# Embedding product of a decoder kernel on unsplit float32 weights and input, with the place of its high part given to the expert weights

## The chip, the cores and the metric

The kernel runs on one core of one Trainium2 chip. The metric is the device time of one execution in microseconds, as a median over runs. All rows below come from one profiled execution of the kernel before.

## What is computed

Four decoder layers on 256 tokens of width 1024, all in float32. A layer mixes tokens (layers 0 and 3 by a gated convolution, layer 1 by retention, layer 2 by a gated spatial product), normalises, sends each token to 2 of 16 experts, normalises again and adds a gated embedding. The embedding product `p[i] @ ple_w_proj[i]`, 256 x 256 by 256 x 1024, is what the change touches.

```python
for i in range(DEPTH):
    ...                                   # mixer, gives mix
    x = _layer_norm(ALPHA * x + mix, ln_g[i, 0], ln_b[i, 0])
    ffn = _moe(x, router_w, router_b, moe_w_gate[i], moe_w_up[i], moe_w_down[i])
    x = _layer_norm(ALPHA * x + ffn, ln_g[i, 1], ln_b[i, 1])
    emb = p[i] @ ple_w_proj[i]
    gate = jax.nn.sigmoid(x @ ple_w_gate[i] + ple_b_gate[i])
    x = x + gate * emb
```

## The kernel before

All weights but the experts' come in slots of 128 x 2048 float32, 1 MB each, in one numbered order: a layer's mixer slots, one slot for the embedding product (its number is `starts[L][1]`, called n here), four for the gate. They are loaded by SyncE's queue (SP) into a ring of six `raw` places. Each slot is then split for a product in reduced float32 (`fp32r`): ScalarE copies the high part into one of four `high` places (`w_hi`, `split_slot` at line 1180), VectorE writes the rest over the raw place (`w_lo`, `rest` at line 1467), and TensorE adds three partial products, high by high, low by high, high by low (`product`, lines 569 to 571). The tokens are two tiles of 128 rows, t = 0 and 1. The first four gate slots of tile 0 are the exception: line 713 multiplies them unsplit in float32 straight from the raw place.

The embedding product stands in `route`, between the mixer and the experts. Its input `p` is transposed by TensorE in the layer's first group and split too (`pT`, ScalarE's copy and VectorE's rest). `embed(t, i)` issues 12 partial products per tile. In layers 0 and 3 the 12 of tile 0 come in a row ahead of eight filling matmuls (`keep_running`, line 586) and the transposes of x's tile 1 (line 580). In layers 1 and 2 they alternate with the router's narrow products (`logit`, line 887, 16 columns). Two of tile 1 stand ahead of the router's products of tile 1, and ten behind them, while VectorE chooses the experts (lines 1754 to 1801).

Then come the experts: 96 slots of 1 MB per layer, each read once (line 962). For them `expert_places` (line 70) gives out every place that is free: the six raw places, the four high places, work memory and some others, in a ring. `wait_place` says what a first load into a place waits for: a raw or high place waits for the count `weights_used`, the number of slots that TensorE is done with. SP issues the loads in one order, so a load that waits holds up all behind it. A place that is in the ring is loaded again when TensorE has used its slot; the high places leave the ring one by one from the middle of the stage on, since results are kept there.

Of the kernel before, what the change touches and what calls it, by code (L numbers as in the profile page):

```python
# [5 lines left out]
P = 128  # L6
D = 1024
# [15 lines left out]
RING = 6  # L23
# [46 lines left out]
def expert_places():  # L70

    starts, out = slot_starts(), []
    for layer in range(DEPTH):
# [4 lines left out]
        early, late = {0: (work, []), 1: (work[2:], work[:2]), 2: (work[:3], work[3:])}[layer % 3]  # L78
        ring = [("bias", 0), *early, raw[5], raw[4], raw[3], high[3], raw[2], high[2], raw[1], high[1], *late, ("norm", 0),
                raw[0], high[0], ("x", 0)]  # L80
        n_first = len(ring) + 2
# [71 lines left out]
def build(nc, A, out):  # L153
# [9 lines left out]
    with ctx:  # L163
# [32 lines left out]
        x_whole = xg[:, 0, :, :]  # L196
        emb, emb_r = arena("emb", EMB, T, D), arena("emb_r", EMB, T * D, dt=FR)
        ln_par = arena("ln_par", NORM, 2, D)
# [94 lines left out]
        p_in = emb[:, 1, 0:T * PLE].rearrange("p (t n) -> p t n", t=T)  # L293
        pT = [emb_r[:, D + 512 * i:D + 512 * (i + 1)].rearrange("p (j n) -> p j n", j=2) for i in (1, 0)]

# [4 lines left out]
        xt_hi = sem("xt_hi")  # L300
        pt_hi, y_hi, y_ready = sem("pt_hi"), sem("y_hi"), sem("y_ready")
        oT_hi = sem("oT_hi")
# [50 lines left out]
        def wait_over(eng, L, engine, step, r, p):  # L353
# [3 lines left out]
            eng.wait_ge(over[L][engine], n * PAIRS * r + n * p + OVER[engine].index(step) + 1)  # L357

        places, load_order = zip(*expert_places())
        def expert_slot(L, k):  # L360
# [4 lines left out]
        def expert_arrivals(L, k):  # L365

            place = places[L][k]
            return 16 * (sum(places[i].count(place) for i in range(L)) + places[L][:k + 1].count(place))

        def last_use(L, place):  # L370
# [41 lines left out]
        def _(sp):  # L412
# [11 lines left out]
            def wait_place(L, k):  # L424
# [7 lines left out]
                elif kind == "high":  # L432
                    sp.wait_ge(weights_used, n - (n - i) % HIGH + 1)
                elif kind == "bias":
# [119 lines left out]
        def _(pe):  # L554
# [7 lines left out]
            def slot(n):  # L562

                pe.wait_ge(lo_ready, n + 1)
                return quarters(n)
# [312 lines left out]
            def route(L):  # L878
# [11 lines left out]
                def embed(t, i):  # L890

                    c, j, k = i // 6, i // 3 % 2, i % 3
                    w = quarters(n_emb)
                    a, b = third_of[k]
                    last = mm(psum[:, 2 * t + c, :], tiled(pT)[a][:, j, t, :], w[b][:, 2 * j + c, :],
                              start=i % 6 == 0, stop=i % 6 == 5)
                    if i == 11:
                        last.then_inc(*((weights_used, 1) if t else (emb_in_psum, 1)))

                pe.wait_ge(rw_ready, 1)  # L900
                pe.wait_ge(lo_ready, n_emb + 1)
                if L % 3 == 0:
                    for i in range(12):
                        embed(0, i)
                    keep_running(8, 7)
                    transpose_tile(k, 1)
                for i in range(24):
                    if i % 12 == 0:
                        turned_quad(k, 0, i // 12)
                    if L % 3 and i % 2 == 0:  # L910
                        embed(0, i // 2)
                    logit(0, i)
                if L % 3:
                    transpose_tile(k, 1)
                pe.wait_ge(mix_read, L + 1)
                for i in range(2):
                    embed(1, i)
                for q in range(2):
# [7 lines left out]
                last.then_inc(logits_done, 1)  # L926
                for i in range(2, 12):
                    embed(1, i)
# [242 lines left out]
        def _(act):  # L1171
# [19 lines left out]
            def split_behind(used):  # L1191

                while split[0] < min(used + HIGH, stop[0]):
                    split_slot(split[0])
                    split[0] += 1
# [17 lines left out]
            def first_group(L, save):  # L1213

                n = starts[L][0]
                split_behind(n)
                save_tile(3 * L, 1)
                act.wait_ge(pt_in_psum, L + 1)
                copy(pT[0], psum[:, 2, :].rearrange("p (j n) -> p j n", j=2)).then_inc(pt_hi, 1)
# [226 lines left out]
        def _(dve):  # L1446
# [32 lines left out]
            def split_slot(n):  # L1479

                dve.wait_ge(hi_ready, n + 1)
                for L in range(DEPTH):
                    i = n - starts[L][2] - 0
                    if 0 <= i < WHOLE:
                        wait_whole(L, i)
                rest(w_lo[:, n % RING, :], raw[:, n % RING, :], w_hi[:, n % HIGH, :]).then_inc(lo_ready, 1)

            def split_behind(used):

                while split[0] < min(used + HIGH, stop[0]):  # L1490
                    split_slot(split[0])
                    split[0] += 1
# [39 lines left out]
            def first_group(L):  # L1532
# [454 lines left out]
```

## Time and profile before

| What | Value |
|---|---|
| median of 3 runs | 1696.86 us (1693.86 to 1698.3) |
| span of the profiled execution | 1691.1 us |
| TensorE (PE) busy | 1649.8 us, 98% |
| VectorE (DVE) busy | 704.2 us, 42% |
| ScalarE (ACT) busy | 466.6 us, 28% |
| read from memory | 532.07 MB, 315 GB/s over the span |

The span runs from the first to the last instruction; the median of the runs lies 5.8 us above it. Ends of matmuls are modelled, so a busy TensorE is not TensorE at its peak. Idle time in brackets behind a row is the time in which the engine waited, and after the arrow stands what released it. One float32 matmul leaves two records for TensorE, one `fp32r` matmul leaves one.

### The profile page before, as it was taken

How to read it: one execution, taken by the hardware profiler on the slowest of the kernel's cores; microseconds unless marked ns; L12 is line 12 of the kernel's file. 1: busy time of each engine (PE TensorE's matmuls, PEld its weight loads, DVE VectorE, ACT ScalarE, POOL GpSimd, SP SyncE). 2: the span in 40 equal slices, each digit the busy share in tenths (PEclk: the TensorE clock that was granted, in tenths of full speed). 3: DMA queues.
4: the chain of work that ended last, by engine and by line, in shares of the span. 5: the costliest groups of instructions: out<-in, count | busy, mean ns of one | idle time of the engine just before them, and what ended most of it. 6: DMA issues, size and time to landing. Idle time of an engine off the chain costs nothing.

```text
span 1691.1 us, 18070 instructions
## 1 busy us (share of the span) xinstructions
PE 1649.8 (98%) x7628; PEld 971.2 (57%) x7628; DVE 704.2 (42%) x1036; ACT 466.6 (28%) x550; POOL 46.8 (3%) x47
## 2 busy tenths in 40 slices
PE   7999999999999999999999999999999999999998
PEld 6874433368777844333588777634334887443335
DVE  4572111184657721111757755511115657211117
ACT  4531111144443311110444442211102552111112
POOL 0000000100000000001010000000010000000010
PEclk9999999999999999999999999999999999999999
DMA  7499999955443899999544445999997549999992
GB/s 288 171 376 352 422 421 421 419 228 198 153 172 110 350 421 421 421 421 420 228 167 189 172 174 225 415 421 421 422 420 313 205 181 371 359 423 420 421 421 90
DMA packets 75146, 534.43 MB, mean 316 GB/s; under 512 B 8976, under 2 KB 9136, under 8 KB 10544
## 3 DMA queue, kind: packets, MB, share of 16 engines
q1 hardware_dynamic: 73728, 530.95, 77.4%
q0 software_dynamic: 1328, 2.21, 0.4%
q8 instruction: 65, 1.06, 0.3%
q14 instruction: 25, 0.20, 0.0%
HBM read 532.07 MB, written 1.05 MB: 315 GB/s over the span
## 4 chain that ended last, share of the span: by engine, by line
PE 81%; DVE 9%; DMA 6%; ACT 2%; issue 1%; SPq 0%; DVEq 0%; ACTq 0%
PE psum L962 36%; PE psum L569 9%; PE psum L571 9%; PE psum L570 9%; PE psum L954 4%; DMA expert_work<-in_experts 4%; PE psum L972 4%; PE psum L713 3%; DVE w_lo L1467 3%; PE psum L580 3%; DMA x<-in_experts 1%; PE psum L887 1%; ACT w_hi L1175 1%; DVE work_r L1467 1%; PE psum L1027 1%
## 5 line engine op out<-in xcount | busy, mean ns | idle before, releaser
L1467 DVE TENSOR_TENSOR w_lo<-raw,w_hi 128x2048 fp32r<-128x2048 f32 x120 | 271.2, 2287 | 157.7 <-ACT w_hi L1175 152.5
L569 PE MATMUL psum<-w_hi,xT_hi 128*128 128x512 f32 x640 | 255.4, 399 | 7.2 <-DVE w_lo L1467 6.4
L571 PE MATMUL psum<-w_hi,xT_lo 128*128 128x512 f32 x640 | 250.3, 391 | 0.0
L570 PE MATMUL psum<-w_lo,xT_hi 128*128 128x512 f32 x640 | 250.2, 391 | 0.0
L1175 ACT ACTIVATE w_hi<-raw 128x2048 fp32r<-128x2048 f32 x120 | 224.4, 1909 | 87.0 <-PE psum L571 83.0
L1175 ACT ACTIVATE work<-psum 128x512 f32<-128x512 f32 x152 | 89.4, 598 | 395.8 <-PE psum L571 206.8
L962 PE MATMUL psum<-raw,xg 128*64 128x512 f32 x728 | 171.8, 598 | 0.0
L569 PEld LDWEIGHTS psum<-w_hi,xT_hi 128*128 128x128 f32 x640 | 120.8, 189 | 37.1 <-issue 7.4
L570 PEld LDWEIGHTS psum<-w_lo,xT_hi 128*128 128x128 f32 x640 | 121.0, 189 | 25.8 <-issue 1.2
L571 PEld LDWEIGHTS psum<-w_hi,xT_lo 128*128 128x128 f32 x640 | 120.7, 189 | 25.8
L962 PE MATMUL psum<-expert_work,xg 128*64 128x512 f32 x520 | 122.7, 598 | 0.0
L1175 ACT ACTIVATE xg<-psum 128x512 f32<-128x512 f32 x72 | 42.6, 597 | 256.2 <-PE psum L954 225.3
L1467 DVE TENSOR_TENSOR work_r<-psum,work_r 128x512 fp32r<-128x512 f32 x52 | 34.5, 687 | 176.0 <-ACT work_r L1175 176.0
L962 PE MATMUL psum<-raw,work 128*64 128x512 f32 x424 | 98.4, 593 | 2.2 <-DMA raw<-in_experts 2.2
L962 PEld LDWEIGHTS psum<-raw,xg 128*64 128x64 f32 x728 | 48.3, 136 | 86.2 <-issue 83.5
L569 PE MATMUL psum<-w_hi,work_r 128*128 128x512 f32 x224 | 89.4, 399 | 8.6 <-DVE work_r L1467 7.5
L571 PE MATMUL psum<-w_hi,work_r 128*128 128x512 f32 x224 | 87.7, 391 | 0.0
L570 PE MATMUL psum<-w_lo,work_r 128*128 128x512 f32 x224 | 87.6, 391 | 0.0
L954 PEld LDWEIGHTS psum<-work_r 128*128 128x128 f32 x512 | 66.1, 189 | 33.9 <-issue 29.2
L954 PE MATMUL psum<-work_r 128*128 128x256 f32 x512 | 74.7, 290 | 2.7 <-DVE work_r L1801 2.7
L1467 DVE TENSOR_TENSOR w_hi<-psum,w_hi 128x512 fp32r<-128x512 f32 x24 | 16.6, 691 | 138.1 <-ACT w_hi L1175 138.1
L1833 DVE TENSOR_REDUCE cg<-psum 128x1 f32<-128x256 f32 x32 | 13.6, 424 | 145.0 <-PE psum L1027 145.0
(172 smaller groups left out, 1743.0 us busy)
## 6 DMA issues: line engine op xcount, KB each, us to landing
raw<-in_experts SPq DMA_DIRECT2D x144, 1024.0 KB, 15.1
raw<-in_slots SPq DMA_DIRECT2D x120, 1024.0 KB, 4.9
expert_work<-in_experts SPq DMA_DIRECT2D x104, 1024.0 KB, 15.7
expert_high<-in_experts SPq DMA_DIRECT2D x60, 1024.0 KB, 13.0
expert_bias<-in_experts SPq DMA_DIRECT2D x24, 1024.0 KB, 13.8
x<-in_experts SPq DMA_DIRECT2D x24, 1024.0 KB, 17.3
expert_norm<-in_experts SPq DMA_DIRECT2D x20, 1024.0 KB, 15.4
expert_y<-in_experts SPq DMA_DIRECT2D x4, 1024.0 KB, 15.3
```

What stands on the lines that cost most here:

```text
L569: mm(out, lhs[0], rhs[0], start=start, stop=False)
L570: mm(out, lhs[0], rhs[1], start=False, stop=False)
L571: return mm(out, lhs[1], rhs[0], start=False, stop=stop)
L580: last = nc.tensor.transpose(psum[:, bank, i * P:(i + 1) * P], c, ident[:, :])
L713: last = mm(bank, x_whole[:, 2 * at + j, 0:P], w[:, 2 * j + c, :], start=start, stop=stop)
L887: return mm(psum[:, 4, t * NE:(t + 1) * NE], xT[a][:, j, t * P:(t + 1) * P], rw_split[b][:, j, :], start=i == 0, stop=i == 23)
L954: last = mm(psum[:, bank, j * SEQ:(j + 1) * SEQ], x_split[a][:, t, chunk], pick[:, t, Q * SEQ:(Q + 1) * SEQ], start=t + a == 0, stop=t + a ...
L962: last = mm(psum[columns(e), bank, :], lhs(j, e), w[:, 2 * j + e, :], start=start and j == 0, stop=stop and j == 1)
L972: last = mm(psum[:, bank0 + 2 * t + c, :], where[:, t * P:(t + 1) * P], what[i][:, c * NB:(c + 1) * NB], start=start and i == 0, stop=stop ...
L1027: last = nc.tensor.transpose(psum[:, 7, t * P:(t + 1) * P], pw[:, t, :], ident[:, :])
L1175: return nc.scalar.activation(dst, src, func)
L1467: return tt(lo, whole, hi.bitcast(F), ALU.subtract)
```

## The change

The embedding slot is no longer split. `embed` takes the raw place and the unsplit transpose of `p`, both in float32: four products per tile in place of twelve. ScalarE's and VectorE's split loops pass over the slot, the rest of `pT` goes, and TensorE waits for the slot's landing, not for its split. The high place that the slot would have used (number n mod 4, `high[0]`) has its last user four slots earlier, so its wait is for slot n - 4 now, and in the ring it moves from the last but one turn to the turn behind `raw[4]`.

```diff
-        ring = [("bias", 0), *early, raw[5], raw[4], raw[3], high[3], raw[2], high[2], raw[1], high[1], *late, ("norm", 0),
-                raw[0], high[0], ("x", 0)]
+        ring = [("bias", 0), *early, raw[5], raw[4], high[0], raw[3], high[3], raw[2], high[2], raw[1], high[1], *late, ("norm", 0),
+                raw[0], ("x", 0)]
...
-        pT = [emb_r[:, D + 512 * i:D + 512 * (i + 1)].rearrange("p (j n) -> p j n", j=2) for i in (1, 0)]
+        pT = emb[:, 1, 512:1024].rearrange("p (j n) -> p j n", j=2)
...
-                    sp.wait_ge(weights_used, n - (n - i) % HIGH + 1)
+                    sp.wait_ge(weights_used, n - 1 - (n - 1 - i) % HIGH + 1)
...
-                    c, j, k = i // 6, i // 3 % 2, i % 3
-                    w = quarters(n_emb)
-                    a, b = third_of[k]
-                    last = mm(psum[:, 2 * t + c, :], tiled(pT)[a][:, j, t, :], w[b][:, 2 * j + c, :],
-                              start=i % 6 == 0, stop=i % 6 == 5)
-                    if i == 11:
+                    c, j = divmod(i, 2)
+                    last = mm(psum[:, 2 * t + c, :], pT[:, j, t * P:(t + 1) * P], whole[:, 2 * j + c, :],
+                              start=j == 0, stop=j == 1)
+                    if i == 3:
...
-                pe.wait_ge(lo_ready, n_emb + 1)
+                pe.wait_ge(slot_full[n_emb % RING], 16 * (n_emb // RING + 1))
+                whole = quarters_of(raw[:, n_emb % RING, :])
...
-                    if L % 3 and i % 2 == 0:
-                        embed(0, i // 2)
+                    if L % 3 and i % 6 == 0:
+                        embed(0, i // 6)
...
-                    split_slot(split[0])
+                    if split[0] not in whole_slots:
+                        split_slot(split[0])
...
-                dve.wait_ge(pt_hi, L + 1)
-                rest(pT[1], psum[:, 2, :].rearrange("p (j n) -> p j n", j=2), pT[0]).then_inc(pt_ready, 1)
```

On SP, in layer 0, behind the last mixer and embedding slots, the queue before holds these loads (`raw` and `expert_high` are the ring places of the slots, `expert_xg` is the place that waits for the router's scores):

```order
L468 DMA raw<-in_experts 128x2048 x3
L468 DMA expert_high<-in_experts 128x2048
L468 DMA raw<-in_experts 128x2048
L468 DMA expert_high<-in_experts 128x2048
L468 DMA raw<-in_experts 128x2048
L468 DMA expert_high<-in_experts 128x2048
L468 DMA expert_y<-in_experts 128x2048
L468 DMA expert_norm<-in_experts 128x2048
L468 DMA expert_xg<-in_experts 128x2048
L468 DMA raw<-in_experts 128x2048
L468 DMA expert_high<-in_experts 128x2048
L468 DMA x<-in_experts 128x2048
```

and now these:

```order
L473 DMA raw<-in_experts 128x2048 x2
L473 DMA expert_high<-in_experts 128x2048
L473 DMA raw<-in_experts 128x2048
L473 DMA expert_high<-in_experts 128x2048
L473 DMA raw<-in_experts 128x2048
L473 DMA expert_high<-in_experts 128x2048
L473 DMA raw<-in_experts 128x2048
L473 DMA expert_high<-in_experts 128x2048
L473 DMA expert_y<-in_experts 128x2048
L473 DMA expert_norm<-in_experts 128x2048
L473 DMA expert_xg<-in_experts 128x2048
L473 DMA raw<-in_experts 128x2048
```

The last `expert_high` load, which stood behind the embedding product, stands third now, ahead of ten others.

On VectorE, in layer 0, between the layer norm of tile 0 (the first row below is its last operation) and the row addition and statistics of tile 1, before:

```order
L1560 SCALAR_TENSOR_TENSOR x<-x,nrstd,ln_par 128x512 x2
L1467 TENSOR_TENSOR w_lo<-raw,w_hi 128x2048
L1503 SCALAR_TENSOR_TENSOR x<-x,psum 128x512
L1504 BN_STATS stats<-x 128x6
L1503 SCALAR_TENSOR_TENSOR x<-x,psum 128x512
L1504 BN_STATS stats<-x 128x6
```

and now:

```order
L1563 SCALAR_TENSOR_TENSOR x<-x,nrstd,ln_par 128x512 x2
L1508 SCALAR_TENSOR_TENSOR x<-x,psum 128x512
L1509 BN_STATS stats<-x 128x6
L1508 SCALAR_TENSOR_TENSOR x<-x,psum 128x512
L1509 BN_STATS stats<-x 128x6
```

The rest of the embedding slot is gone from between them.

On TensorE, in layer 1, behind the mixer's last products, the embedding products of tile 0 (`emb_r` or `emb` on the right) among the router's (`rw_hi`, `rw_lo`), the first half before:

```order
L895 MATMUL psum<-w_hi,emb_r 128x512
L887 MATMUL psum<-rw_hi,xT_hi 128x16 x2
L895 MATMUL psum<-w_lo,emb_r 128x512
L887 MATMUL psum<-rw_hi,xT_hi 128x16 x2
L895 MATMUL psum<-w_hi,emb_r 128x512
L887 MATMUL psum<-rw_lo,xT_hi 128x16 x2
L895 MATMUL psum<-w_hi,emb_r 128x512
L887 MATMUL psum<-rw_lo,xT_hi 128x16 x2
```

and now:

```order
L898 MATMUL psum<-raw,emb 128x512
L892 MATMUL psum<-rw_hi,xT_hi 128x16 x4
L892 MATMUL psum<-rw_lo,xT_hi 128x16 x2
L898 MATMUL psum<-raw,emb 128x512
L892 MATMUL psum<-rw_lo,xT_hi 128x16 x2
L892 MATMUL psum<-rw_hi,xT_lo 128x16 x4
```

Where two narrow products stood between two wide ones, six do now.

## Rows read from the trace of the kernel before

**Rows 1.** Page, busy us of each engine (share of the span) and instructions

```profile
PE 1649.8 (98%) x7628; PEld 971.2 (57%) x7628; DVE 704.2 (42%) x1036; ACT 466.6 (28%) x550; POOL 46.8 (3%) x47
```

**Rows 2.** Stretches: us, busy PE, PEld, DVE, ACT, POOL, clock, DMA share, GB/s

```profile
144.00:172.00 28.00, 28.00 (x140) 11.78 (x138) 4.60 (x8) 4.18 (x7) 0.00 (x0) 1.00 0.96 360
176.00:324.00 148.00, 148.00 (x706) 56.81 (x707) 22.79 (x42) 18.51 (x31) 4.93 (x5) 1.00 1.01 421
576.00:800.00 224.00, 219.35 (x1070) 95.09 (x1068) 49.05 (x105) 33.99 (x57) 4.95 (x5) 0.99 1.01 421
```

**Rows 3.** Waits of TensorE, whole run: us in total, times, longest us

```profile
PE psum L962 <- DMA raw<-in_experts: 2.2, 5, 0.7
PE psum L962 <- DMA expert_high<-in_experts: 1.8, 1, 1.8
PE psum L962 <- DMA expert_work<-in_experts: 1.8, 4, 0.5
...
PE psum L962 <- DMA x<-in_experts: 0.5, 1, 0.5
```

**Rows 4.** Waits of TensorE, layer 1's expert stage, 594 to 820 us

```profile
PE psum L962 <- DMA raw<-in_experts: 1.5, 3, 0.7
```

**Rows 5.** Chain that ended last, layer 0: start us, us, what

```profile
315.32 22.93 DMA x<-in_experts
...
349.17 6.87 PE psum L713 x16
```

**Rows 6.** Timeline, TensorE, layer 0: start us, us, engine, line, operation

```profile
109.64 1.03 PE L580 MATMUL psum<-const,x 128*128 128x128 f32 x8
110.43 0.48 PE L895 MATMUL psum<-w_hi,emb_r 128*128 128x512 f32 x1
...
113.25 1.90 PE L586 MATMUL psum<-const 128*128 128x512 bf16 x8
116.31 1.32 PE L580 MATMUL psum<-const,x 128*128 128x128 f32 x8 [1.15 <-DVE x L1560]
...
126.69 1.20 PE L895 MATMUL psum<-w_hi,emb_r 128*128 128x512 f32 x2
```

**Rows 7.** Timeline, VectorE, layer 0, behind the mixer

```profile
107.33 2.28 DVE L1467 TENSOR_TENSOR w_lo<-raw,w_hi 128x2048 fp32r<-128x2048 f32 x1
109.54 0.68 DVE L1503 SCALAR_TENSOR_TENSOR x<-x,psum 128x512 f32<-128x512 f32 x1
...
110.86 0.67 DVE L1503 SCALAR_TENSOR_TENSOR x<-x,psum 128x512 f32<-128x512 f32 x1
```

**Rows 8.** Timeline, TensorE, layer 1, embedding and router

```profile
580.28 0.39 PE L895 MATMUL psum<-w_hi,emb_r 128*128 128x512 f32 x1
...
585.95 1.32 PE L580 MATMUL psum<-const,x 128*128 128x128 f32 x8 [0.16 <-DVE x L1560]
587.03 0.47 PE L895 MATMUL psum<-w_hi,emb_r 128*128 128x512 f32 x1
...
587.57 0.51 PE L887 MATMUL psum<-rw_hi,xT_hi 128*128 128x16 f32 x4
```

**Rows 9.** Timeline, VectorE, layer 3, choice of experts

```profile
1441.21 0.19 DVE L1782 SCALAR_TENSOR_TENSOR key<-psum,chosen 128x32 f32<-128x32 f32 x1 [0.81 <-PE psum L934]
```

**Rows 10.** Stretches, TensorE alone: us, busy PE, clock, DMA share, GB/s

```profile
120.00:130.00 10.00, 10.00 (x39) 0.50 0.79 306
...
591.00:594.00 3.00, 3.00 (x8) 0.50 1.03 429
```

**Rows 11.** Timeline, SP's queue, layer 0: issues

```profile
93.04 11.53 SPq L468 DMA_DIRECT2D raw<-in_experts  x2
...
131.19 0.43 SPq L468 DMA_DIRECT2D expert_high<-in_experts  x1
...
136.84 0.33 SPq L468 DMA_DIRECT2D expert_bias<-in_experts  x1
```

**Rows 12.** Timeline, SP's queue, layer 1

```profile
571.39 3.05 SPq L468 DMA_DIRECT2D raw<-in_experts  x2
```

More of the change, by code:

```diff
@@ L196, in build @@
         x_whole = xg[:, 0, :, :]
-        emb, emb_r = arena("emb", EMB, T, D), arena("emb_r", EMB, T * D, dt=FR)
+        emb = arena("emb", EMB, T, D)
         ln_par = arena("ln_par", NORM, 2, D)
@@ L300, in build @@
         xt_hi = sem("xt_hi")
-        pt_hi, y_hi, y_ready = sem("pt_hi"), sem("y_hi"), sem("y_ready")
+        y_hi, y_ready = sem("y_hi"), sem("y_ready")
         oT_hi = sem("oT_hi")
@@ L357, in wait_over @@
             eng.wait_ge(over[L][engine], n * PAIRS * r + n * p + OVER[engine].index(step) + 1)
+        whole_slots = [proj for _, proj, _ in starts]
         places, load_order = zip(*expert_places())
@@ L368, in expert_arrivals, with split_count @@
             return 16 * (sum(places[i].count(place) for i in range(L)) + places[L][:k + 1].count(place))
+        def split_count(n):
+            return n + 1 - sum(proj < n for _, proj, _ in starts)
         def last_use(L, place):
@@ L562, in slot @@
             def slot(n):
-                pe.wait_ge(lo_ready, n + 1)
+                pe.wait_ge(lo_ready, split_count(n))
                 return quarters(n)
@@ L890, in embed @@
                 def embed(t, i):
-                    c, j, k = i // 6, i // 3 % 2, i % 3
-                    w = quarters(n_emb)
-                    a, b = third_of[k]
-                    last = mm(psum[:, 2 * t + c, :], tiled(pT)[a][:, j, t, :], w[b][:, 2 * j + c, :],
-                              start=i % 6 == 0, stop=i % 6 == 5)
-                    if i == 11:
+                    c, j = divmod(i, 2)
+                    last = mm(psum[:, 2 * t + c, :], pT[:, j, t * P:(t + 1) * P], whole[:, 2 * j + c, :],
+                              start=j == 0, stop=j == 1)
+                    if i == 3:
                         last.then_inc(*((weights_used, 1) if t else (emb_in_psum, 1)))
                 pe.wait_ge(rw_ready, 1)
-                pe.wait_ge(lo_ready, n_emb + 1)
+                pe.wait_ge(slot_full[n_emb % RING], 16 * (n_emb // RING + 1))
+                whole = quarters_of(raw[:, n_emb % RING, :])
                 if L % 3 == 0:
-                    for i in range(12):
+                    for i in range(4):
                         embed(0, i)
@@ L915, in route @@
                 pe.wait_ge(mix_read, L + 1)
-                for i in range(2):
-                    embed(1, i)
+                embed(1, 0)
                 for q in range(2):
@@ L926, in route @@
                 last.then_inc(logits_done, 1)
-                for i in range(2, 12):
+                for i in range(1, 4):
                     embed(1, i)
@@ L1218, in first_group @@
                 act.wait_ge(pt_in_psum, L + 1)
-                copy(pT[0], psum[:, 2, :].rearrange("p (j n) -> p j n", j=2)).then_inc(pt_hi, 1)
+                copy(pT, psum[:, 2, :].rearrange("p (j n) -> p j n", j=2)).then_inc(pt_ready, 1)
                 if L % 3 == 2:
@@ L1479, in split_slot @@
             def split_slot(n):
-                dve.wait_ge(hi_ready, n + 1)
+                dve.wait_ge(hi_ready, split_count(n))
                 for L in range(DEPTH):
@@ L1490, in split_behind @@
                 while split[0] < min(used + HIGH, stop[0]):
-                    split_slot(split[0])
+                    if split[0] not in whole_slots:
+                        split_slot(split[0])
                     split[0] += 1
```

## The prediction

> **What bounds the kernel now.** I read the page first: TensorE is busy for 98% of the span [rows 1], so at first sight only its own work counts. The view by stretches corrects that. Through almost the whole expert stage the 16 DMA engines are full at 421 GB/s, and TensorE is busy beside them (second and third line of [rows 2]): two engines run side by side, and the question is which one is late at the end of a layer's 96 weight slots. A slot is 1.049 MB, so 1.049 / 421 makes 2.49 us of transfer for each. Third, the waits of TensorE on expert transfers: 2.2 + 1.8 + 1.8 + 0.5 = 6.3 us in the whole run [rows 3], and at least 1.8 + 1.5 of it in layer 1 [rows 3, 4]; that leaves at most 3.0 us for layers 0, 2 and 3, about 1.0 us each. Fourth, the chain of waits: the last slot of layer 0 was issued at 315.32 us and landed 22.93 us later (first of [rows 5]), and each layer ends on such a transfer. So at a layer's end the weights are late, but only by about 1 us in three layers and by 3.3 us or more in layer 1. That small number is all that more lead can win, and it is also what hides a later TensorE.
>
> Whether more lead arrives depends on what fills the DMA engines early in the stage, and there the layers differ. In layer 0 (layer 3 is alike) they run below full rate from 144 to 172 us, 360 GB/s (first line of [rows 2]): every place for a slot is taken, and each load waits until TensorE has used up an earlier one (the bias place is loaded a second time at 136.84 us, right behind its first use [rows 11]). In layer 1 (layer 2 is alike) they are full from 576 us on (third line of [rows 2]), and the stream that never breaks again begins with the load at 571.39 us [rows 12].
>
> **What the change removes and adds on TensorE.** It removes 24 products per layer (three partial products of the split) and adds 8 in whole float32. The old ones are 12 in the 2.82 us from 110.43 to 113.25 us [rows 6], 0.235 us each, 5.64 us per layer. For the new ones the nearest row has the same shapes and types: line 713 does 8 in 6.87 us (two records for each matmul, hence x16) (second of [rows 5]), 0.859 us each, 6.87 us per layer. TensorE thus has 1.23 us more work per layer, 4.9 us in all.
>
> The Trainium skill, page FP8 and Floating Point Precision, section TensorE Precision Notes, says that a true float32 product takes four passes through the array; counted as 4 against 3 at 0.235 us that would be 1.88 us more per layer, an estimate. The row on line 713 gives the smaller 1.23, and the measured row decides.
>
> **Layers 0 and 3, up to the experts.** The split of the embedding slot on VectorE goes: 2.28 us from 107.33 us, which ended after TensorE was nearly through with the mixer (its transposes start at 109.64 us) and so pushed the row addition to 109.54 and its second half to 110.86 us [rows 6, 7]. Without it the first half can start up to 1 us earlier and the second waits for the last product, which ends just behind 109.64; I take 1.0 us for both, bounds 0 and 1.32. The layer norm behind them ends that much earlier, at 115.3 instead of 116.31 us. But TensorE comes later: its four products take 3.44 us instead of 2.82, and the eight filling matmuls follow. It was idle for 1.15 us before the transposes at 116.31 [rows 6], so it is free at 116.31 - 1.15 + 0.62 = 115.78 us. The transposes start there: 0.5 us earlier. Next comes one product of tile 1 ahead of the router's products, 0.86 us in place of two, which take 0.54 us (587.03 to 587.57 [rows 8]): 0.3 us lost. The scores are 0.2 us earlier. The last three products (2.58 us for ten, 2.35 us) lie in the shadow of the choice of experts on VectorE in layer 0; in layer 3 VectorE waits 0.81 us for the rank that stands behind them [rows 9], so a loss of 0.2 us at full clock, 0.45 us at half, counts there. Layer 0: -0.2 us; layer 3: 0 us. I call both 0. The bound below is a gain of 1.0 us each (the products hide altogether). The one above is a loss of 1.0 us: from 120 to 130 us the granted clock is 0.50, 1.2 GHz (first line of [rows 10]). The ten products that start at 126.69 us [rows 6] do seven at 0.47 us until 130 and three at 0.235 behind it, to 130.7 us; three long ones that stay at 1.718 us to the end would end at 126.5 + 5.15 = 131.65 us.
>
> **Layers 1 and 2, up to the experts.** Here VectorE's split does not push anything that TensorE waits for (TensorE waits only 0.16 us for the layer norm [rows 8]), so nothing is won. Tile 0's products alternate with the router's: 5.67 us from 580.28 to 585.95 us before. Of these 2.82 are the twelve products, so 2.85 are the router's 24. With four products of 0.859 the stretch takes 2.85 + 3.44 = 6.29 us, 0.62 more, of which the 0.16 us of waiting hides a part: 0.5 us. The one product of tile 1 costs 0.3 us as above. The experts start 0.8 us later, bounds 0.3 and 1.8 (the last products at half clock, as above).
>
> **What that does to a layer's end.** In layers 1 and 2 the transfers do not wait for TensorE any more, so their end stays where it is and the 0.8 us comes out of TensorE's waits: all of it in layer 1 (at least 3.3 us there), about all of it in layer 2 (1.0 us). I take 0 for layer 2, bounds -0.3 and +0.8. In layers 0 and 3 the loads follow TensorE until about 172 us, so a shift of the start moves the end by the same amount.
>
> **The place that becomes free.** In the queue the load into the high part's place moves from behind the embedding product (131.19 us in layer 0) to the load that waits for the fourth slot before it, at 93.04 us [rows 11]. It passes ten others in the queue, the one that waits for the scores among them. In layer 0 the queue issued nothing for some 11 us behind that load (the row's two loads take 11.53 us), so 2.49 us of transfer are done early there, and the lead is lost again: the number of places is the same, they are all taken at 136.84 us in either kernel, and from there each load waits for a use. Worth 0. In layer 1 the fourth slot before frees its two places at 571.39 us; the next load was issued at 571.39 + 3.05 - 0.33 = 574.11 us (the row ends with the second issue, of 0.33 us), 2.72 us later, of which the first transfer fills 2.49. So the place closes a hole of 0.23 us, in layer 2 the same: -0.2 us in layer 1, within its bounds in layer 2. One cost: the load that waits for the scores now has one more transfer of 2.49 us ahead of it, and TensorE needs it as the fourth slot. In layers 1 and 2 a wait there takes from the same slack.
>
> The smaller edits I cost at nothing: one VectorE operation less on the transposed input (0.68 us, as the row of that shape [rows 7]; TensorE is in the mixer's first slots meanwhile, and if that cover were gone the 0.68 us per layer would be won), one ScalarE copy less per layer, on an engine that is busy 28% of the span [rows 1], and TensorE's wait for the split of the slot, which becomes a wait for its landing, an earlier event.
>
> **The sum.** 0 (layer 0) - 0.2 (layer 1) + 0 (layer 2) + 0 (layer 3) = -0.2 us on a span of 1691.1 us; the median 1696.86 us lies 5.8 us above that span, so 1696.7 us. Bounds: -1.0 - 0.3 - 0.3 - 1.0 = -2.6 us and 1.0 + 0.1 + 0.8 + 1.0 = +2.9 us; the three runs before spread by -3.0 and +1.4 us around the median. That makes 1691.3 to 1701.2 us.
>
> **Rivals.** 1. The lead is kept: the extra slot stays ahead through the stage and TensorE's waits vanish, at most 2.49 us in layer 1 and 1.0 in each of the others: 5.5 us faster, 1691.4. For it speak the 6.3 us of waits; against it that the same number of places fills up before 144 us. The Trainium skill, page Perfetto Trace Analysis, section Identifying Performance Opportunities, reads bubbles that repeat on an engine as a sign of too few buffers; by that rule this rival would hold. 2. The clock stays up: in layers 0 and 3 TensorE's idle 1.15 us ahead of the router goes, and with it perhaps the fall to 0.50 that follows. From 120 to 126.69 us the router's products are on the path; at full clock they take half: 3.3 us in each of two layers, 1690.0. The Trainium skill, page Perfetto Trace Analysis, section Matmul Optimizations, asks for matmuls back to back for this reason. Against it: in layers 1 and 2, with 0.16 us of idle time, the clock falls too (0.50 at 591 to 594 us, second line of [rows 10]). 3. Slower: in layers 1 and 2 six narrow router products now stand between two wide ones, where two stood. If the granted clock falls to 0.50 inside this stretch, its 6.29 us double: 7.1 us later with the 0.8, less 3.3 in layer 1 and 1.0 in layer 2, 9.9 us slower, 1706.8. It decides from 3.9 us more per layer on (2 x (3.9 + 0.8) less the 4.3 that hide), 60% of the stretch at half clock. Against it: four wide products of 0.859 still fill more than half of it. 4. The products are paid in full, no wait hides them: 4.9 us, 1701.8. 5. The change doesn't do what it says: the load into the free place is issued no earlier than before, because something else in the queue ahead of it waits. The time stays, 1696.9.
>
> **How the numbers follow.** The forecast has 0.68, rival 1 0.10, rival 2 0.06, rival 3 0.06, rival 4 0.06, rival 5 0.04. About 0.3%, 5.1 us, is what a measurement of this kernel can tell from no change. Faster by more: half of rival 1 and rival 2, 0.11. Slower by more: rival 3 and half of rival 4, 0.09. Within: 0.80. The range from 1691 to 1702 us holds the forecast, rivals 1, 4 and 5, and leaves out 2 and 3, 0.12.
>
> **What would show it.** Right: the transposes of layer 0 about 0.5 us sooner behind the layer norm, those of layer 1 about 0.5 us later; the same start-to-end time of the expert stage in layer 0, with the rate below 421 GB/s at its start; shorter waits for transfers in layers 1 and 2 at the same landing of the last slot; products of 0.86 us. Wrong: a last landing in layer 1 that is more than 1 us earlier or later, a granted clock that differs from the one before in the router's stretch, or products off 0.86 us.

## The result and the profile after

| | median (runs) | ratio to before, 95% interval |
|---|---|---|
| before | 1695.83 us (13) | |
| changed | 1690.29 us (13) | 0.9967 [0.9959, 0.9975] |

The change makes the kernel 5.5 us faster. The forecast was 1696.7 us, and the measured time lies 0.7 us below its range. In the runs that list span and time together the time lies 1.8 to 1.9 us above the span. The profiled execution of before, with a span of 1691.1 us, thus took about 1693 us itself; most of the 5.8 us that the prediction put between span and median is the spread between executions. Profile after: span 1689.0 us, time 1690.9 us.

The page's busy times (answers to [rows 1]) and the stretches of [rows 2], after:

```profile
PE 1655.0 (98%) x7596; PEld 965.5 (57%) x7596; DVE 693.8 (41%) x1028; ACT 458.5 (27%) x546; POOL 46.9 (3%) x47
```

```profile
144.00:172.00 28.00, 28.00 (x138) 11.79 (x139) 4.60 (x8) 4.65 (x8) 0.00 (x0) 1.00 0.93 357
176.00:324.00 148.00, 148.00 (x708) 56.76 (x706) 22.12 (x42) 19.11 (x32) 4.93 (x5) 1.00 1.01 421
576.00:800.00 224.00, 221.95 (x1068) 93.19 (x1067) 48.27 (x104) 33.81 (x57) 4.95 (x5) 0.99 1.01 421
```

TensorE is busy 5.2 us longer, and the kernel is faster all the same. That 4.9 us were worked out is no proof: a second profile of the same kernel (the control below), with fewer stretches at half clock, has 1651.9 us, 2.1 more than before. The rate from 144 to 172 us is still under 421 GB/s. SP's queue in layer 0, after (against [rows 11]):

```profile
89.78 4.82 SPq L473 DMA_DIRECT2D raw<-in_experts  x2
94.65 0.43 SPq L473 DMA_DIRECT2D expert_high<-in_experts  x1
105.48 0.33 SPq L473 DMA_DIRECT2D raw<-in_experts  x1
...
136.12 0.33 SPq L473 DMA_DIRECT2D expert_bias<-in_experts  x1
```

The load into the high part's place is issued at 94.65 us instead of 131.19, and the bias place's second load comes 0.7 us sooner, as the first gather does (line 957, the products that collect the tokens for the experts): no lead is left. Waits of TensorE for expert transfers, whole run (against [rows 3]):

```profile
PE psum L965 <- DMA expert_work<-in_experts: 1.3, 2, 0.6
...
PE psum L965 <- DMA raw<-in_experts: 0.7, 2, 0.4
PE psum L965 <- DMA x<-in_experts: 0.5, 1, 0.5
...
PE psum L965 <- DMA expert_xg<-in_experts: 0.3, 1, 0.3
```

2.8 us are left of 6.3. Part of that is spread: three more profiles of the kernel before have 3.3, 5.7 and 5.0 us, the control has 3.9. TensorE in layer 0 (against [rows 6]) and at tile 0's router in layer 1 (against [rows 8]):

```profile
110.88 1.03 PE L585 MATMUL psum<-const,x 128*128 128x128 f32 x8
111.75 3.60 PE L898 MATMUL psum<-raw,emb 128*128 128x512 f32 x8
115.19 1.89 PE L591 MATMUL psum<-const 128*128 128x512 bf16 x8
116.92 1.04 PE L585 MATMUL psum<-const,x 128*128 128x128 f32 x8
...
132.05 1.21 PE L957 MATMUL psum<-work_r 128*128 128x256 f32 x8 [0.63 <-DVE work_r L1804]
```

```profile
578.94 1.02 PE L898 MATMUL psum<-raw,emb 128*128 128x512 f32 x2
...
584.97 1.09 PE L585 MATMUL psum<-const,x 128*128 128x128 f32 x8
```

Four products take 115.19 - 111.75 = 3.44 us, the 0.859 us each of the prediction. The idle 1.15 us ahead of the transposes in layer 0 is gone. In layer 1 tile 0's stretch takes 584.97 - 578.94 = 6.03 us against 5.67.

Two comparisons carry the reading of all runs. **The way to the experts**, from the mixer's last transposes to the first gather: in layer 0 before 132.76 - 109.64 = 23.12 us, after 132.05 - 110.88 = 21.17; in layer 3 23.01 and 22.84; in layers 1 and 2 it is 0.85 us longer after. The first gather of layer 0 before, TensorE:

```profile
132.76 0.98 PE L954 MATMUL psum<-work_r 128*128 128x256 f32 x6 [0.73 <-DVE work_r L1801]
```

**The waits "issue"**, in which TensorE waits for nothing that the profile shows. They stand in the waits of the kernel before (whole run, columns as in [rows 3]), and I had passed over them:

```profile
PE psum L580 <- issue: 1.3, 1, 1.3
...
PE psum L586 <- issue: 0.3, 1, 0.3
```

The longer one in its timeline, TensorE, at the end of layer 1:

```profile
816.08 1.03 PE L580 MATMUL psum<-const,x 128*128 128x128 f32 x8 [1.27 <-issue]
```

After the change there is no such row. Where they stand (layer 1's end, and 1657 us at layer 3's) TensorE has just skipped a block of code for overfull experts, which this input never needs.

### The profile page after: what moved, and what is told of

Its sections match the earlier page's. It is cut to its first block, busy times and chain, and to the rows that moved or that the text cites. A ratio compares the mean times of both kernels' runs of the same rounds, so it can differ in the third digit from the quotient of the medians.

```text
span 1689.0 us, 17990 instructions
## 1 busy us (share of the span) xinstructions
PE 1655.0 (98%) x7596; PEld 965.5 (57%) x7596; DVE 693.8 (41%) x1028; ACT 458.5 (27%) x546; POOL 46.9 (3%) x47
## 4 chain that ended last, share of the span: by engine, by line
PE 87%; DVE 6%; DMA 4%; ACT 2%; issue 1%; SPq 0%; ACTq 0%; DVEq 0%
PE psum L965 38%; PE psum L574 10%; PE psum L576 10%; PE psum L575 10%; PE psum L975 4%; PE psum L957 4%; PE psum L718 3%; PE psum L585 3%; DVE w_lo L1471 2%; PE psum L898 2%; DMA x<-in_experts 1%; PE psum L892 1%; ACT w_hi L1178 1%; DMA raw<-in_experts 1%; DMA expert_xg<-in_experts 1%
## 5 line engine op out<-in xcount | busy, mean ns | idle before, releaser
L1471 DVE TENSOR_TENSOR w_lo<-raw,w_hi 128x2048 fp32r<-128x2048 f32 x116 | 262.1, 2288 | 159.5 <-ACT w_hi L1178 154.9
L1178 ACT ACTIVATE w_hi<-raw 128x2048 fp32r<-128x2048 f32 x116 | 216.7, 1909 | 58.7 <-PE psum L576 54.8
L1178 ACT ACTIVATE work<-psum 128x512 f32<-128x512 f32 x152 | 89.4, 599 | 396.3 <-PE psum L576 206.8
L965 PE MATMUL psum<-raw,xg 128*64 128x512 f32 x744 | 176.0, 597 | 0.0
L965 PE MATMUL psum<-expert_work,xg 128*64 128x512 f32 x488 | 115.9, 600 | 0.0
L574 PE MATMUL psum<-w_hi,work_r 128*128 128x512 f32 x224 | 91.0, 406 | 8.6 <-DVE work_r L1471 7.5
L965 PE MATMUL psum<-raw,work 128*64 128x512 f32 x408 | 94.8, 593 | 0.7 <-DMA raw<-in_experts 0.7
L576 PE MATMUL psum<-w_hi,work_r 128*128 128x512 f32 x224 | 89.8, 401 | 0.0
L1178 ACT ACTIVATE xT_hi<-psum 128x512 fp32r<-128x512 f32 x48 | 26.5, 594 | 190.1 <-PE psum L585 135.4
```

The costliest lines, as they stand in the source:

```text
L574: mm(out, lhs[0], rhs[0], start=start, stop=False)
L576: return mm(out, lhs[1], rhs[0], start=False, stop=stop)
L965: last = mm(psum[columns(e), bank, :], lhs(j, e), w[:, 2 * j + e, :], start=start and j == 0, stop=stop and j == 1)
L1178: return nc.scalar.activation(dst, src, func)
L1471: return tt(lo, whole, hi.bitcast(F), ALU.subtract)
```

## The experiments

Three theories to begin with: the early place (rival 1), the way to the experts in layers 0 and 3, the products.

**Control.** The changed kernel again.

> The changed kernel once more, beside the others of this group on the same chip. Every theory expects 1690.3 us, 5.5 below the kernel before. Three theories are held against each other in this group. Place theory (rival 1 of the prediction): the place that is loaded early keeps one slot of lead, and this shortens TensorE's waits for weights in all four layers. Route theory: the place is worth 0.2 us as predicted, and the gain comes from the way to the experts in layers 0 and 3 (VectorE's split gone, layer norm earlier, shorter half-clock stretch). Products theory: the eight products in float32 themselves are cheaper than predicted, wherever they stand.

1689.96 us, 0.9966 [0.9954, 0.9979]. The way to the experts in layer 0 was 132.72 - 109.88 = 22.84 us this time, not 21.17: the length varies between two values. The mixers vary too: in the profile after, the granted clock is also 0.50 for 3.4 us from 985.7 us and for 3.4 us from 1395.4 us, in the control it stays at 1.00 there, and from the last expert product ahead of them to their ends the mixers of layers 2 and 3 take 1.6 and 1.8 us longer with these stretches. Of the 20 profiles nine have the first and seven the second, in both kernels, so two single profiles can lie 3 us apart for this alone.

**The early place undone.**

```diff
-        ring = [..., raw[5], raw[4], high[0], raw[3], ..., raw[0], ("x", 0)]
+        ring = [..., raw[5], raw[4], raw[3], ..., raw[0], high[0], ("x", 0)]
-                    sp.wait_ge(weights_used, n - 1 - (n - 1 - i) % HIGH + 1)
+                    sp.wait_ge(weights_used, n - (n - i) % HIGH + 1)
```

> The changed kernel with the order of loads of the kernel before: the high part's place has its old turn at the end of the ring and its old wait for the embedding slot itself. Products and split work are as in the changed kernel. Place theory: the gain goes, 1695 to 1696 us. Route theory: 1690.5 us (0.2 slower than the changed kernel). Products theory: 1690.5 us too; the next run tells the two apart.

1690.33 us, 0.9963 [0.9950, 0.9976], as fast as the changed kernel and the control as far as can be told (both intervals reach 2 us to each side). The early turn is worth nothing like the 5.5 us of rival 1, which falls.

**The split kept as well**, on the old order of loads, so that from the kernel before the products differ, and the rest of `pT`, which stays away; as came out later, the length of TensorE's code too. Leaving out that rest shows no gain: from layer 0's last expert product to the way of layer 1 it takes 236.2 us, before 236.4.

```diff
-                    if split[0] not in whole_slots:
-                        split_slot(split[0])
+                    split_slot(split[0])
...
+                    rest(w_hi[:, n % HIGH, :], raw[:, n % RING, :], w_hi[:, n % HIGH, :]).then_inc(lo_ready, 1)
```

> As the run before, and ScalarE's copy and VectorE's rest of the embedding slot are still made (the rest is written over the high part, where nobody reads it), at their old turns; TensorE multiplies the raw place in float32 and waits for the split as in the kernel before. So only the products differ from the kernel before. Place theory: as before, 1695.5 to 1696.5 us. Route theory: 1695.8 us plus up to 1 us (longer products on the path of layers 0 and 3, hidden in layers 1 and 2), so 5 us slower than the run with the old order of loads and without the split. Products theory: 1691 us.

1693.83 us, 0.9989 [0.9980, 0.9998]: 3.5 us slower than without the split, 2.0 faster than before; none of the three theories had this time. The way to the experts is 23.8 us in layers 0 and 3.

**The place taken away altogether** (`high[0]` out of the ring, nothing in its stead).

> The changed kernel without the high part's place in the ring at all: one place fewer for expert weights in all four layers. Place theory: one slot of lead less than with the place early, 2.49 us in each layer where it is lost for good, so 1698 to 1706 us, and the waits of TensorE for expert weights grow by as much. Route and products theory: where the transfers are at their full rate, a place fewer changes little; 1690.5 to 1692.5 us.

1698.39 us, 1.0017 [1.0008, 1.0026], 8.4 us above the control, as the place theory had it and not the other two. Waits for `raw`, `expert_work` and `expert_high` are 3.3, 2.9 and 1.8 us, against 1.3, 1.3 and 0.2 in the control. From the first gather to the last slot the stages are 2.5, 3.9 and 1.7 us longer than in the control in layers 0, 2 and 3, and as long in layer 1. A place more counts; the turn at which it is first loaded does not.

**Where the split costs.** The run split_kept with the split left out in layers 0 and 3 alone (`whole_slots = [starts[0][1], starts[3][1]]`):

> The run split_kept (products in float32, old order of loads, split of the embedding slot still made) with the split left out in layers 0 and 3 and kept in layers 1 and 2 alone. Route theory: the 3.5 to 4 us that the split cost are all in layers 0 and 3, where VectorE's part delays the layer norm of tile 1 by 1 us each and the half-clock stretch behind it is longer: 1689.9 us, as without any split. If the split costs the same in every layer: 1691.9 us, halfway to 1693.8.

1690.39 us, 0.9968 [0.9957, 0.9978], as without any split: what it costs is in layers 0 and 3. And the changed kernel with VectorE kept busy there:

```diff
                 split_behind(end - 3)
+                if L % 3 == 0:
+                    ...
+                    step(tt(emb[:, 0, :], raw[:, end % RING, 0:D], raw[:, end % RING, D:2 * D], ALU.subtract))
+                    dve.wait_ge(dve_step, steps[0])
+                    step(tt(emb[:, 0, :], raw[:, end % RING, 0:D], raw[:, end % RING, D:2 * D], ALU.subtract))
```

> The changed kernel with VectorE kept busy by two operations of 128 x 1024 (about 2.3 us, their result is used by nobody) at the place in layers 0 and 3 where the rest of the embedding slot stood; ScalarE's copy stays away. Route theory with VectorE as its cause: the layer norm of tile 1 and with it the transposes of x come 1 us later again in each of the two layers, and the time is 1692 to 1693.8 us. If ScalarE's copy was what cost: 1689.9 us.

1695.59 us, 0.9996 [0.9987, 1.0006]: the whole gain gone, more than expected. Its timeline, VectorE, then TensorE, layer 0:

```profile
108.43 1.22 DVE L1929 TENSOR_TENSOR emb<-raw 128x1024 f32<-128x1024 f32 x1
109.68 1.23 DVE L1931 TENSOR_TENSOR emb<-raw 128x1024 f32<-128x1024 f32 x1
110.82 0.68 DVE L1508 SCALAR_TENSOR_TENSOR x<-x,psum 128x512 f32<-128x512 f32 x1
```

```profile
110.74 1.03 PE L585 MATMUL psum<-const,x 128*128 128x128 f32 x8
...
117.61 1.32 PE L585 MATMUL psum<-const,x 128*128 128x128 f32 x8 [0.67 <-DVE x L1563]
```

The transposes wait 0.67 us for the layer norm again, and the way to the experts is 134.78 - 110.74 = 24.04 us in layer 0. VectorE's part alone brings it back, without ScalarE's copy. The way is 1.2 to 2.9 us longer than in the profiles without a split; not all of the 5.3 us is accounted for by it, and this profile also has both of the mixers' stretches at half clock.

**The clock inside that way.** TensorE alone in layer 0, first after, then the control (columns as in [rows 10]):

```profile
122.20:128.90 6.70, 6.70 (x22) 0.50 0.95 383
```

```profile
120.60:130.70 10.10, 10.10 (x32) 0.50 0.84 320
```

In the nine profiles whose layers 0 and 3 have float32 products, no split and no other reordering (after, c_after, place_late, place_none, keep_12, code_longer, skip_at_edge, half_12, half_12_code), 18 layers: the granted clock is 0.50 for 6.8 us in nine of them, and the way takes 21.2 us; for 10.2 us in the other nine, and it takes 22.8. With the work on VectorE (before four times, code_shorter, code_shorter_0, split_kept, products_alone, vector_busy) it was 10.2 us in 17 layers of 18, 13.7 in one, and never 6.8. That it is the idle time ahead of the router which makes the difference, as rival 2 had it, is not shown by this; that the short stretch was seen only without the work on VectorE is.

**TensorE's code.** The changed kernel has 64 instructions fewer for TensorE, 16,856 after 16,920 (counted in the compiled code). The page's part on DMA queues (packets, MB, share) has one queue of instruction loads that fits these numbers, the same in both kernels:

```profile
q8 instruction: 65, 1.06, 0.3%
```

16,920 / 65 is just over 256 instructions for each load; that loads begin at multiples of 256 is inferred, and the runs below test it. The instruction behind layer 1's skip was number 8169 = 31 x 256 + 233, with 23 left in its load, and is 8137 now. Layer 3's was 16,639 = 64 x 256 + 255, the last of its load. Both are places of waits. Matmuls added to or taken from the skipped blocks move these places and execute nothing. The run code_longer has this edit on the changed kernel, code_shorter has `range(3)` on the kernel before:

```diff
-                                for j in range(4):
+                                for j in [0, *range(4)]:
```

> The changed kernel with eight matmuls more in each of the four blocks for overfull experts. These blocks are skipped with this input, so nothing more is executed; only TensorE's code is longer, and the instruction behind each skip lies at the same position in the code as in the kernel before. Code theory: the 1.27 us in which TensorE of the kernel before waited behind the skip in layer 1 for nothing but its instructions (and about 0.3 us at the end of layer 3) come back: 1691.5 us against 1689.9 of the changed kernel. If the position of the code does nothing: 1689.9 us, and no such wait in layer 1.

1692.20 us, 0.9981 [0.9972, 0.9990], 2.2 us slower than the control. The waits are back, 1.2 us behind the skip of layer 1 and 1.3 behind that of layer 3, in its waits:

```profile
PE psum L591 <- issue: 1.3, 1, 1.3
PE psum L585 <- issue: 1.2, 1, 1.2
```

> The kernel before with eight matmuls fewer in each of the four skipped blocks (a part of the work for overfull experts is left out; with this input none of it is executed). The instruction behind each skip lies where it lies in the changed kernel. Code theory: the 1.27 us of layer 1 go, and about 0.3 us of layer 3: 1694.2 us against 1695.8. If the position does nothing: 1695.8 us.

1690.47 us, 0.9974 [0.9964, 0.9983]: no such wait in its profile, and the kernel before is 4.9 us faster without any change to what it executes. That is more than the 1.6 us foreseen and than the waits I had seen.

> The kernel before, profiled a second time. Code theory: TensorE waits again 1.27 us for nothing that the profile shows behind the skip of layer 1; behind the skip of layer 3, where the first profile of it shows 0.3 us, the wait is 0.3 to 1.3 us (1.3 us stood there in the run code_longer, at the same position of the code). If these waits were chance, they stand elsewhere or not at all.

In this profile the waits add up to 2.6 us. In its timeline, TensorE, at the ends of layers 1 and 3:

```profile
814.79 1.03 PE L580 MATMUL psum<-const,x 128*128 128x128 f32 x8 [1.04 <-issue]
```

```profile
1658.66 0.59 PE L586 MATMUL psum<-const 128*128 128x512 bf16 x2 [1.34 <-issue]
```

**The products alone**: split_kept with code_longer's edit.

> The run split_kept with the eight matmuls more in each skipped block, so that skips lie as in the kernel before: from the kernel before only the products themselves differ (eight in float32 for 24). As predicted (hidden in layers 1 and 2, 0 to 0.5 us each in layers 0 and 3): 1695.3 to 1696.3 us. If the products are paid in each layer, as split_kept against code_shorter has it (3.2 us with skips and split alike): 1698.5 us. By code_longer's difference of 2.2 us on top of split_kept: 1696.0 us.

1696.56 us, 1.0004 [0.9995, 1.0013]: 0.8 us, not to be told from 0. The way to the experts is 0.85 us longer in layers 1 and 2, and their stages are 0.9 and 1.0 us shorter (first gather to last slot: 208.40 and 204.55 us, before 209.27 and 205.52). In layers 0 and 3 it is 0.7 to 0.8 us longer, 1.6 in all. The same comparison at the other position of the code, split_kept against code_shorter, gives 1693.83 - 1690.47 = 3.4 us; both fit the 1.6 us of the traces within their intervals.

**Half of the products left out in layers 1 and 2** (four of the eight in each), by `if L % 3 and j == 0: return`:

> The changed kernel without half of the embedding products in layers 1 and 2 (the first 128 rows of the embedding's input are left out there): four products of 0.86 us less in each of the two layers, three of them, 2.6 us, ahead of the router's scores. As predicted (the stage's end is set by the transfers, which do not follow TensorE): at most 0.5 us faster, 1689.5 us. If TensorE's time ahead of the experts is paid in layers 1 and 2: 5.2 us faster, 1684.7 us.

1695.45 us, 0.9997 [0.9988, 1.0006]: neither theory. With less work it is 5 us slower than the changed kernel. The clock is 0.50 for 17.1 us in layer 1 and 13.7 in layer 2, where the changed kernel has at most 3.4 us each; and a wait stands behind the skip of layer 2, in its timeline:

```profile
1298.18 0.59 PE L591 MATMUL psum<-const 128*128 128x512 bf16 x2 [2.10 <-issue]
```

That skip starts at 12,554 = 49 x 256 + 10, ten instructions into a load, and leads into the next one. Two runs part the causes. The changed kernel with its skip of layer 2 at 49 x 256 + 8 (`range(3 if L < 2 else 4)`):

> The changed kernel with eight matmuls fewer in each of the skipped blocks of layers 0 and 1 (a part of the work for overfull experts is left out; with this input none of it is executed). The skip of layer 2 then lies where it lay in the run half_12, in which TensorE waited 2.10 us behind it for nothing that the profile shows; the other skips lie where no such wait was seen. Code theory: the 2.1 us stand behind the skip of layer 2 again and the time is 1692 us, against 1690 of the changed kernel. If half_12's wait came from its missing products: no such wait, 1690 us.

1691.31 us, 0.9976 [0.9964, 0.9988]. Its time can't be told from the changed kernel's. But the wait was foretold for this place, and it is there in the timeline, by the position alone:

```profile
1294.31 0.59 PE L591 MATMUL psum<-const 128*128 128x512 bf16 x2 [2.16 <-issue]
```

And half_12 with eight matmuls more in the skipped blocks of layers 1 and 2, which moves its skip of layer 2 to 49 x 256 + 26:

> The run half_12 (half of the embedding products of layers 1 and 2 left out) with eight matmuls more in the skipped blocks of these layers, so that the skips lie as in the changed kernel. Code theory: the 2.1 us behind the skip of layer 2 go, 1693.4 us. It stays slower than the changed kernel then, since the granted clock is 0.50 for 17.1 and 13.7 us around the router's products of layers 1 and 2, where the changed kernel has 3.4 us each (clock theory: four wide products fewer among the router's narrow ones, and the clock falls). If the clock were not the cause: 1689 us or less.

1692.61 us, 0.9982 [0.9972, 0.9992]: the wait is gone, and it is still 2.3 us slower than the changed kernel (the intervals touch), with a way to the experts that is 1.5 to 2.1 us longer in layers 1 and 2 (22.18 and 21.88 us). Stretches of TensorE alone at the routers of layers 1 and 2 (columns as in [rows 10]):

```profile
586.00:595.00 9.00, 8.78 (x29) 0.50 1.02 423
1071.00:1084.00 13.00, 12.55 (x45) 0.50 1.01 419
```

The whole stretches are at 0.50, 1.2 GHz: without half of the wide products among the narrow ones the clock stays down, and that costs more than the products that went.

**What the position is worth in the kernel before.** Another edit of its skipped blocks, in layer 0 alone:

```diff
-                                for j in range(4):
+                                for j in range(4 if L else 1):
```

> The kernel before with 24 matmuls fewer in the skipped block of layer 0 alone (a part of the work for overfull experts is left out; with this input none of it is executed). No skip lies where a wait was seen, and none where it lay in code_shorter. That run was 4.5 to 5 us faster than the kernel before, while the waits in the two profiles of the kernel before add up to 1.6 and 2.6 us. If the waits for instructions are all that the position changes: 1693 us, 2.2 to 2.6 us faster. If code_shorter's value was right, and more hangs on the position than the waits that the profile shows: 1690.7 us.

1691.24 us, 0.9973 [0.9964, 0.9982], 4.1 us faster; its profile has waits of 1.0 us in all, none over 0.2.

> The kernel before, a third profile. Its waits behind the skips added up to 1.6 and 2.6 us in the first two profiles; taking them away by the position of the code made it 4.1 and 4.9 us faster. If the waits are all of it, they add up to 3 us or more in most executions. If something else hangs on the position, they stay at 1.6 to 2.6 us.

> The kernel before, a fourth profile, for the same question: waits behind the skips of 3 us or more if they are all that the position of the code costs, 1.6 to 2.6 us if not.

The waits add up to 2.9 and 2.8 us, between the two expectations. So they are 1.6, 2.6, 2.9 and 2.8 us in four profiles. In code_longer and products_alone they are 2.5 and 2.2 us. Four comparisons give the position 2.2 (code_longer), 2.7 (products_alone over split_kept), 4.9 and 4.1 us. Up to 2.9 us are shown as waits, 2.5 on average over the four profiles; the intervals of the last two begin at 2.9 and 3.0 us, and what they have beyond the waits stays open. One trace of it is layer 2's stage: 205.5, 206.7, 208.8 and 206.8 us in the four profiles, 205.6 in both runs with shorter code. Position alone does not make it: with the positions of the kernel before, code_longer and products_alone have 204.5 and 204.6 us there (their experts start 0.85 us later).

**A faster version.** First the one product ahead of tile 1's scores moved behind them (late_first):

```diff
-                embed(1, 0)
                 for q in range(2):
...
-                for i in range(1, 4):
+                for i in range(4):
                     embed(1, i)
```

Then, on top, the last product moved behind the rank of the chosen experts (rank_between):

```diff
-                for i in range(4):
+                for i in range(3):
                     embed(1, i)
...
                 mm(psum[:, 0, 0:NE], ones[:, :], chosen[:, 1, :], start=False, stop=True
                    ).then_inc(rank_in_psum, 1)
+                embed(1, 3)
```

> The changed kernel with the one product of tile 1 that stands ahead of the router's products moved behind them, to the other three, in all four layers. On the path to the scores 0.86 us go in each layer; TensorE may wait for ScalarE's copy of the transposed rows instead, and the four late products have less room before the choice of experts is done (0.56 us in layer 1 of the second profile of the changed kernel). If the way to the scores counts in all layers: 1 to 2 us faster, 1688.5 us. If it counts in layers 0 and 3 alone: 1689.3 us. If the late products then stand in the way: 1690 us or more.

1688.76 us, 0.9953 [0.9939, 0.9967], 1.2 us under the control's median, which the intervals can't tell apart. VectorE waits for the rank (line 936, the product from which it makes the lists for the gathers), which stands behind the half-clock products of layer 0, in its timeline:

```profile
131.10 0.19 DVE L1784 SCALAR_TENSOR_TENSOR key<-psum,chosen 128x32 f32<-128x32 f32 x1 [2.11 <-PE psum L936]
```

> The run late_first with the last of the four products of tile 1 moved behind the rank of the chosen experts, where TensorE waits for VectorE's lists. In late_first VectorE waited 2.11 us in layer 0 for the rank, which stood behind four products at half clock. If that wait counts: 1.5 us less in layers 0 and 3 each when the products run at half clock there, 1686.5 to 1687.5 us against 1688.8 of late_first. If the product then stands in the way of the first gather: 1688.8 us or more.

1684.56 us, 0.9935 [0.9920, 0.9949], more than expected and the fastest kernel here. VectorE no longer waits for the rank in layer 0, and the late product fits in while VectorE makes its lists. Timeline of VectorE, then of TensorE:

```profile
128.84 0.19 DVE L1785 SCALAR_TENSOR_TENSOR key<-psum,chosen 128x32 f32<-128x32 f32 x1
129.07 2.50 DVE L1804 TENSOR_TENSOR work_r<-const,key 128x256 fp32r<-128x256 f32 x4
```

```profile
129.10 1.10 PE L898 MATMUL psum<-raw,emb 128*128 128x512 f32 x2
129.88 0.80 PE L957 MATMUL psum<-work_r 128*128 128x256 f32 x4
```

The way to the experts in layer 0 is down to about 20.3 us, and in layers 1 to 3 it is 0.85 us shorter than in late_first.

## Why the prediction was wrong, point by point

- **Products of 0.859 us.** Right: 3.44 us for four.
- **Layers 1 and 2: 0.8 us later, hidden.** Right in the sum: 0.85 us later, and the stage in products_alone is 0.9 to 1.0 us shorter. The parts are right by luck: 0.36 us by tile 0's stretch and 0.48 behind it, where 0.5 and 0.3 were worked out.
- **The early place is worth 0 in layers 0 and 3, 0.2 us in layer 1.** Right within what can be measured (place_late). The rule on repeated bubbles that the prediction weighed for rival 1 (the Trainium skill, page Perfetto Trace Analysis, section Identifying Performance Opportunities) fits place_none, where a place fewer brings 8.4 us of loss; an earlier first load is not a place more.
- **"I call both 0" for layers 0 and 3: wrong in size.** The step that failed is the clock in it. The -0.2 us worked out for layer 0 is what layers show in which the half-clock stretch stayed at 10.2 us (23.01 to 22.84 in layer 3). I took that stretch as fixed, though the prediction names a granted clock that differs there as a sign of being wrong. In half of the layers it is 6.8 us and the way 1.7 us shorter still: on average 22.0 us against 23.3 before, 1.25 us in each layer, 2.5 in both. Rival 2 had this gain from the clock, at 3.3 us per layer and a chance of 0.06; it comes every other time and is worth 1.7. It needs VectorE's split to be gone: with VectorE busy again the short stretch was not seen.
- **What was not in the sum at all: TensorE's code.** "The smaller edits I cost at nothing" counted what is executed, and not that 64 instructions fewer move all code behind them. The waits of 1.3 and 0.3 us behind the skips were in the waits view of before. They go: 1.6 to 2.9 us, 2.5 on average. The Trainium skill, page Runtime: NRT & Kernel Launch, section Instruction fetch mechanics, says that a taken branch to code outside of what was fetched ahead has to wait for its page. Here every skip, with a wait or without, leads into the load right behind its own, and what decides is the place in the load: 0.3 to 1.4 us behind a skip that leads to the last 23 instructions of a load or fewer, 2.1 to 2.2 behind one that starts 8 or 10 instructions into a load.
- **The sum.** The base was 1.0 us high (1696.86 us from 3 runs, 1695.83 from 13), which alone is more than the 0.7 us that the range was missed by; the miss that counts is a change of 5.5 us where 0.2 were forecast. 2.5 + 2.5 = 5.0 us, against 5.5 measured (4.2 to 7.0 by the interval). Rival 1 gave nearly this time, 1691.4, for a reason that the runs refute.

## What to carry to other kernels

Read the "issue" waits of the busiest engine before costing an edit, and where code is skipped, look where the target lies in the loads of instructions: any edit moves it, and padding a block that never runs is a test that executes nothing. A step on VectorE can cost more than the time in which TensorE idles behind it, when the clock stays at half for longer: 0.67 us of idle time in vector_busy, a way that is 1.2 to 2.9 us longer. Work that must run anyway is best put where TensorE waits for another engine, behind what that engine is waiting for.

## What was not expected of the hardware

- The position of TensorE's code alone moved the time by 2.2 to 4.9 us, in a kernel with about 1650 us of matmuls; 1.6 to 2.9 us of it are seen as waits.
- Leaving work out made it slower: with four wide products fewer in each of two routers the granted clock was 0.50 for 17.1 and 13.7 us instead of at most 3.4 each.
- The half-clock stretch of one and the same code came in two lengths, 6.8 and 10.2 us, nine times each in 18 layers.
